# Order of late products, value copies and expert gathers in a two-block transformer kernel

## The chip, the core and the metric

The kernel runs on one core of a Trainium2 chip, in float32 throughout. The metric is the device time of one execution in microseconds (us). Matmuls of full precision are made of three passes: an operand is split into a high half in the reduced float32r format and a low half that holds the rest, and high x high, low x high and high x low are added up in PSUM. `split3` issues these three matmuls.

## The reference

Two blocks run one after the other on 512 tokens of width 1024. The change touches only the first. Cut to what matters:

```python
mod_x = silu(c) @ w_mod + b_mod                     # 6 x 1024 columns; mod_c for the context
px = split(modulate(rms_norm(x, norm1), sh1, sc1) @ w_in)      # 512 tokens, 8 chunks of 512 columns
pc = split(modulate(rms_norm(ctx, norm1), csh1, csc1) @ w_in)  # 256 context tokens
x = x + gt1 * (concat([neighbourhood_attention(...), hgrn2_mixer(...)]) @ w_out)
# peer_ffn, per block of 128 tokens t:
q = (t @ wq)                                        # 8 heads x 2 x 128
s = einsum(q, sub_keys)                             # 128 scores each
s1, i1 = top_k(s[:, :, 0], 16); s2, i2 = top_k(s[:, :, 1], 16)
top, pos = top_k(s1[:, None] + s2[None, :], 16)     # idx: 16 experts of 16384 per head
g = softmax(top); a = gelu(einsum(u[idx], t))
out = einsum(g * a, v[idx])
x = x + gt2 * out
```

The second block (stick-breaking and latent attention) is not touched.

## The kernel before

Phases follow each other, each a block of programs, one per engine, that wait on semaphores.

**Projection (`phase_project`, some 293 us).** The weight `w_in` comes as 32 pieces of 512 KB, in the order of `PIECE_ORDER`: `in0`, `in1`, `in2`, `in6`, `in4`, `in5`, `in3`, `in7`, four pieces each, so `at["in6"]` is 12, `at["in7"]` is 28 and `f_last` is 23. SP loads piece p + 3 into one of three buffers (`piece`), ScalarE makes its high half (`high`) once TensorE has finished piece p - 2, VectorE its low half (`low`), and TensorE multiplies 24 matmuls of 512 columns, and for pieces with context 24 more of 256. In each step p of its loop VectorE did: `low(p + 2)`; silu products; from piece 20 and 24 on `forget_gates`; at steps 25 and 27 `context_scan` and `context_keys` of one direction; and last the late products of `late_at(p)`. There are 56 of these (`late_mod`): each multiplies and sums a 128x1024 piece of modulation weight with a row of silu(c). Their loads (`late_load`) go through two slots, in SP's queue behind piece p + 3: load n waits until product n - 2 is done. `late_at` spread them over steps 2 to 24, two or three each. SP also copies v from `vnat` to the windows `vw` with 32 small DMAs; from step 12 to 19 it issued four in each.

**Mixer (`phase_mix`).** Attention and the recurrence, to some 560 us. Not touched.

**Experts (`phase_peer`).** After the output product come 72 groups g = 4 to 75 of 256 columns: eight of the query product (4 to 11), then 64 of the dense product with `u` over all experts for 384 tokens. Buffers alternate; ScalarE makes the high half of group g + 2 after group g, and GpSimd subtracts for the low half `u_low` up to group 43, VectorE from 44 (`SPREAD_AT`) on. TensorE scores unit u of 16 at the start of group `unit_step(u)`: 6, 8, 10, 12, 14, 16, 18, 20, 23, 25, 27, 29, 32, 34, 36, 38; VectorE selects the top experts (`select`). Units 0 to 3 belong to the last 128 tokens (`SELF`), which get no dense product: their 128 experts per token are gathered row by row. `row_numbers`, behind unit 4's selection, gives the indices. GpSimd gathers row n of `u` for each token (`rows_by_index`, 512 KB) into a ring of five, and VectorE multiplies and sums it (`dot`). Gather n waits for dot n - 5. `pick_step(n)` is the group at which GpSimd issues gather n, `dot_step(n)` the one at which VectorE has dot n in its queue, ahead of that group's selection and behind `low_u`. On GpSimd the gathers of a group came behind its subtraction. Groups 44 to 67 also carry `batch` and `spread`, which lay the gates out over experts. SP spills each gelu tile to memory (`gelu_up`), and ScalarE's gelu waits until its buffer of four is free. Behind group 75 the down product starts, over 64 groups, with one row of `v` gathered some twice a group.

Of the kernel before, what the change touches and what calls it, by code (L numbers as in the profile page):

```python
# [26 lines left out]
ROWS, GW = 8, 64  # L27
NCB, QB, KB = 4, 16, 32
# [78 lines left out]
def phase_project(k):  # L107
    nc, ps = k.nc, k.ps
    with ExitStack() as ctx:
# [90 lines left out]

        LATE_FIRST, LATE_PIECES, MOVES = 2, 23, 8

        def late_at(p):

            first, end = (min(max(q - LATE_FIRST, 0), LATE_PIECES) * LATE // LATE_PIECES for q in (p, p + 1))
            return range(first, end)

# [6 lines left out]
        def _(sp):  # L214
# [39 lines left out]
            for p in range(NP):  # L254
                if p + RAW1 < NP:
                    piece(p + RAW1)
                for n in late_at(p):
                    late_load(n)
                if p == at["in6"]:
                    sp.wait_ge(evac, v_last)  # L260
                if at["in6"] <= p < at["in6"] + MOVES:
                    first = (p - at["in6"]) * NCB * ROWS // MOVES
                    for c, r in (divmod(x, ROWS) for x in range(first, first + NCB * ROWS // MOVES)):
                        k0 = min(max(QB * c - KB // 4, 0), GW - KB)
                        sp.dma_start(k.vw[KB * (r % 4):KB * (r % 4) + KB, 2 * c + r // 4, :],
                                     vnat[GW * (r % 2) + k0:GW * (r % 2) + k0 + KB, r // 2, :]).then_inc(moved, 16)
            sp.wait_ge(late_used, LATE)
# [16 lines left out]
        def _(dve):  # L284
# [47 lines left out]
            def low(p):  # L332
                dve.wait_ge(raw_hi, p + 1)
                dve.tensor_tensor(lows[:, p % 2, :], raw_of(p), highs[:, p % 2, :].bitcast(F32), ALU.subtract)\
                   .then_inc(raw_split, 1)
# [4 lines left out]
            h_lows(ctxT, hc_high, hc_low, 1, KT)  # L340
            low(2)
            dve.wait_ge(sg_c, 2)
# [40 lines left out]
            for p in range(NP):  # L383
                if 2 < p + 2 < NP:
                    low(p + 2)
# [13 lines left out]
                if p == f_last + 1:  # L399
                    forget_gates(1)  # L400
                if p in (f_last + 2, f_last + 4):
                    context_scan((p - f_last) // 2 - 1)
                    context_keys((p - f_last) // 2 - 1)
                for x in late_at(p):
                    late_mod(x)

        @block.scalar
        def _(act):
# [32 lines left out]
            for s, (y, h) in enumerate(((k.xT, h_high), (ctxT, hc_high))):  # L441
                for t in range(KT):
                    act.wait_ge(scaled, KT * s + t + 1)
                    act.activation(h[:, t, :], y[:, t, :], ACT.Identity, scale=a1[:, t, s:s + 1],
                                   bias=m1[:, t, s:s + 1]).then_inc(modulated, 1)
            high(2)
            act.wait_ge(rows_in, 16)
            act.activation(row_gate, c_row, ACT.Sigmoid).then_inc(sg_c, 1)
            n = 0
            for p in range(NP):  # L450
                if 2 < p + 2 < NP:
                    high(p + 2)
# [569 lines left out]


def pick_step(n):

    if n < 44:
        return PICK_AT + (SPREAD_AT - PICK_AT) * n // 44
    if n < 106:
        return SPREAD_AT + BATCHES // EXPERT_TILES * (n - 44) // 62
    return GROUPS - 8 + 8 * (n - 106) // 22  # L1030


def dot_step(n):

    return pick_step(n) + 1

# [14 lines left out]
def phase_peer(k):  # L1051
# [9 lines left out]
    with ExitStack() as ctx:  # L1061
# [150 lines left out]
        def _(pool):  # L1212
# [12 lines left out]

            for x in range(WQ_G + U_G):
                if x + OUT_G < SPREAD_AT:
                    pool.wait_ge(u_hi, PIECES_BEFORE + x + 1)
                    pool.tensor_tensor(u_low[:, x % 2], u_raw[x % 2][:], u_high[:, x % 2].bitcast(F32),  # L1229
                                       ALU.subtract).then_inc(u_split, 1)  # L1230
                for n in picks_at[x + OUT_G]:
                    if n == 0:
                        pool.wait_ge(indexed, 1)
                    rows_by_index(n, k.dram["peer_u"], n)
            for q in range(U_G):
# [1148 lines left out]
```

## Time and profile before

| | us |
|---|---|
| runs, median of 3 (lowest, highest) | 2502.55 (2501.47, 2510.34) |
| the profiled execution | 2501.47 |
| its span | 2499.7 |
| TensorE busy, share of the span | 2338.4, 94% |
| VectorE busy | 1766.7, 71% |
| ScalarE busy | 912.7, 37% |
| GpSimd busy | 622.3, 25% |

In the profile PE is TensorE, PEld its weight loads, DVE is VectorE, ACT ScalarE, POOL GpSimd and SP the queue that issues DMAs; times are us from the start of the span, unless marked ns. L1046 to L1048 are the three passes of `split3`. A row of a timeline gives start, duration, engine, line, operation, what is written and read, and in brackets the idle time of the engine before it and who ended it. A row of the table by stages gives the stretch, its length, busy time and number of instructions of PE, PEld, DVE, ACT and POOL (or of PE alone), the granted clock of TensorE as a share of 2.4 GHz, the mean share of the 16 DMA engines and GB/s. A DMA row ends with KB each and the median us from issue to landing.

### The profile page before, as it was taken

To read this page: it belongs to the slowest core of one execution; us is meant where nothing else is said; L and a number is where in the kernel's file an instruction comes from. 1 tells how busy PE (TensorE), PEld (TensorE's weight loads), DVE (VectorE), ACT (ScalarE), POOL (GpSimd) and SP (SyncE) were. 2 spreads that over 40 slices of the span, in tenths; PEclk is the share of its full clock that TensorE was granted. 3 is DMA by queue.
4 is the path that set the end of the run, shared out by engine and by line. 5 is a ranking of instruction groups with operands and counts; after the bars stand their busy time and mean duration, and the time that the engine had idled before them with its cause. 6 is when DMAs were issued, how large, how long until landed. Compare 5 with 4: busy or idle time off the path is not lost. (4 is left out here: it accounts for less than half of the span.)

```text
span 2499.7 us, 31738 instructions
## 1 busy us (share of the span) xinstructions
PE 2338.4 (94%) x12435; PEld 2039.9 (82%) x12435; DVE 1766.7 (71%) x3152; ACT 912.7 (37%) x1192; POOL 622.3 (25%) x350
## 2 busy tenths in 40 slices
PE   7999897978998999999999799999999899999997
PEld 2888676754898999999999799999999576567775
DVE  6555676743589999999986687878786656654543
ACT  4222233322232333455552233333333434456323
POOL 0000032301346767523334333333330000000000
PEclk9999898989999999999999899999999999999999
DMA  6677300002236777788889999999994322112231
GB/s 245 207 238 236 142 1 1 1 34 84 89 114 219 248 238 239 269 312 314 337 312 376 322 351 353 356 360 353 347 355 146 98 84 64 43 44 67 68 93 68
DMA packets 178245, 489.22 MB, mean 196 GB/s; under 512 B 13712, under 2 KB 80400, under 8 KB 166576
## 3 DMA queue, kind: packets, MB, share of 16 engines
q1 hardware_dynamic: 141232, 352.95, 41.8%
q0 software_dynamic: 36864, 134.23, 13.9%
q8 instruction: 99, 1.62, 0.3%
q14 instruction: 50, 0.41, 0.0%
HBM read 432.60 MB, written 52.43 MB: 194 GB/s over the span
## 5 line engine op out<-in xcount | busy, mean ns | idle before, releaser
L1046 PE MATMUL ps<-h_high,u_high 128*128 128x384 f32 (+1 forms) x1152 | 403.2, 350 | 30.4 <-POOL u_low L1229 20.6
L1047 PE MATMUL ps<-h_low,u_high 128*128 128x384 f32 (+1 forms) x1152 | 395.4, 343 | 0.0
L1048 PE MATMUL ps<-h_high,u_low 128*128 128x384 f32 (+1 forms) x1152 | 395.3, 343 | 0.0
L1046 PE MATMUL ps<-w_high,v_high 128*128 128x384 f32 x1024 | 343.4, 335 | 17.6 <-DVE w_low L1612 17.6
L1048 PE MATMUL ps<-w_high,v_low 128*128 128x384 f32 x1024 | 342.6, 335 | 0.0
L1047 PE MATMUL ps<-w_low,v_high 128*128 128x384 f32 x1024 | 342.6, 335 | 0.0
L1046 PE MATMUL ps<-h_high,w_high 128*128 128x512 f32 x568 | 231.0, 407 | 24.6 <-DVE h_low L2208 10.9
L1046 PEld LDWEIGHTS ps<-h_high,u_high 128*128 128x128 f32 x1152 | 218.9, 190 | 41.6 <-POOL u_low L1229 23.4
L1416 ACT ACTIVATE v_high<-v_raw 128x2048 fp32r<-128x2048 f32 x64 | 122.6, 1916 | 351.2 <-PE ps L1048 351.2
L1596 DVE TENSOR_TENSOR v_low<-v_raw,v_high 128x2048 fp32r<-128x2048 f32 x64 | 146.7, 2293 | 115.1 <-ACT v_high L1416 115.1
L1047 PE MATMUL ps<-h_low,w_high 128*128 128x512 f32 x568 | 224.2, 395 | 0.0
L1048 PE MATMUL ps<-h_high,w_low 128*128 128x512 f32 x568 | 223.8, 394 | 0.0
L1047 PEld LDWEIGHTS ps<-h_low,u_high 128*128 128x128 f32 x1152 | 219.1, 190 | 4.6
L1048 PEld LDWEIGHTS ps<-h_high,u_low 128*128 128x128 f32 x1152 | 218.7, 190 | 5.2
L1222 POOL DMA_INDIRECT mixT<-in_peer_v,row_index x102 | 145.8, 1429 | 264.2 <-DVE row_sum L1589 233.3
L1046 PEld LDWEIGHTS ps<-w_high,v_high 128*128 128x128 f32 x1024 | 192.7, 188 | 17.9 <-issue 17.9
L1222 POOL DMA_INDIRECT mixT<-in_peer_u,row_index x103 | 144.0, 1398 | 253.2 <-DVE row_dot L1541 224.6
L1047 PEld LDWEIGHTS ps<-w_low,v_high 128*128 128x128 f32 x1024 | 192.8, 188 | 0.0
L1048 PEld LDWEIGHTS ps<-w_high,v_low 128*128 128x128 f32 x1024 | 192.6, 188 | 0.0
L1408 ACT ACTIVATE gelu<-ps 128x384 f32<-128x384 f32 x128 | 63.4, 497 | 330.9 <-PE ps L1048 176.4
L2097 DVE TENSOR_TENSOR w_low<-w_raw,w_high 128x1024 fp32r<-128x1024 f32 x70 | 85.8, 1225 | 120.7 <-ACT w_high L1971 120.6
L1046 PEld LDWEIGHTS ps<-h_high,w_high 128*128 128x128 f32 x568 | 108.3, 191 | 59.6 <-issue 16.9
(405 smaller groups left out, 4587.4 us busy)
## 6 DMA issues: line engine op xcount, KB each, us to landing
v_raw<-in_peer_v SPq DMA_DIRECT2D x64, 1024.0 KB, 6.8
w_raw<-in_w SPq DMA_DIRECT2D x100, 512.0 KB, 3.6
u_first<-in_uT SPq DMA_DIRECT2D x32, 1024.0 KB, 6.1
u_second<-in_uT SPq DMA_DIRECT2D x32, 1024.0 KB, 6.4
xT<-in_late_w SPq DMA_DIRECT2D x56, 512.0 KB, 4.4
gelu_up<-gelu SPq DMA_DIRECT2D x128, 192.0 KB, 7.0
gates<-gates_sb SPq DMA_DIRECT2D x12, 2048.0 KB, 12.7
weighted<-gelu_up SPq DMA_DIRECT2D x64, 384.0 KB, 6.8
```

The costliest lines, as they stand in the source:

```text
L1046: pe.matmul(out, wh, mh, start=start, stop=False)
L1047: pe.matmul(out, wh, ml, start=False, stop=False)
L1048: return pe.matmul(out, wl, mh, start=False, stop=stop)
L1222: pool.indirect_dma_start(out=row_of(total), out_offset=None, in_=table, in_offset=bass.IndirectOffsetOnAxis(ap=row_no[:, n:n + 1], axis=0))\
L1408: act.activation(gel[:, x % 4, :], ps[:, x % 4, 0:DENSE], ACT.Gelu).then_inc(u_ev, 1)
L1416: act.activation(v_high[:, g % 2], v_raw[:, g % 2], ACT.Copy).then_inc(v_hi, 1)
L1596: dve.tensor_tensor(v_low[:, g % 2], v_raw[:, g % 2], v_high[:, g % 2].bitcast(F32), ALU.subtract)\
L2097: dve.tensor_tensor(wlo[:, i % SPLITS, :], raw[:, i % RAWS, :], whi[:, i % SPLITS, :].bitcast(F32), ALU.subtract).then_inc(w_low, 1)
```

## The change

In the projection the late products are spread over pieces 0 to 26 (27 pieces) instead of 2 to 24, and VectorE has them at the head of each step, ahead of `low(p + 2)`, not at its end; `low(2)` and `high(2)` move into step 0. The context scans come at steps 25 and 26. The 32 copies of v are issued all in step 12. In the experts' phase GpSimd issues the gathers of a group ahead of its subtraction. 36 gathers fall to groups 16 to 43 (before 44), 64 to 44 to 67 (before 62) and 28 to 68 to 75 (before 22); the dots of the first 36 come two groups behind their gather, the others one, as before.

```diff
@@ phase_project
-        LATE_FIRST, LATE_PIECES, MOVES = 2, 23, 8
+        late_pieces = at["in7"] - 1
 
         def late_at(p):
 
-            first, end = (min(max(q - LATE_FIRST, 0), LATE_PIECES) * LATE // LATE_PIECES for q in (p, p + 1))
-            return range(first, end)
+            return range(min(p, late_pieces) * LATE // late_pieces, min(p + 1, late_pieces) * LATE // late_pieces)
@@ SP
-                if at["in6"] <= p < at["in6"] + MOVES:
-                    first = (p - at["in6"]) * NCB * ROWS // MOVES
-                    for c, r in (divmod(x, ROWS) for x in range(first, first + NCB * ROWS // MOVES)):
+                    for c in range(NCB):
                         k0 = min(max(QB * c - KB // 4, 0), GW - KB)
-                        sp.dma_start(k.vw[KB * (r % 4):KB * (r % 4) + KB, 2 * c + r // 4, :],
-                                     vnat[GW * (r % 2) + k0:GW * (r % 2) + k0 + KB, r // 2, :]).then_inc(moved, 16)
+                        for r in range(ROWS):
+                            sp.dma_start(k.vw[KB * (r % 4):KB * (r % 4) + KB, 2 * c + r // 4, :],
+                                         vnat[GW * (r % 2) + k0:GW * (r % 2) + k0 + KB, r // 2, :]).then_inc(moved, 16)
@@ VectorE
             h_lows(ctxT, hc_high, hc_low, 1, KT)
-            low(2)
             dve.wait_ge(sg_c, 2)
...
             for p in range(NP):
-                if 2 < p + 2 < NP:
+                for x in late_at(p):
+                    late_mod(x)
+                if p + 2 < NP:
                     low(p + 2)
...
-                if p in (f_last + 2, f_last + 4):
-                    context_scan((p - f_last) // 2 - 1)
-                    context_keys((p - f_last) // 2 - 1)
-                for x in late_at(p):
-                    late_mod(x)
+                if f_last + 1 < p <= f_last + 3:
+                    context_scan(p - f_last - 2)
+                    context_keys(p - f_last - 2)
@@ ScalarE
-            high(2)
             act.wait_ge(rows_in, 16)
             act.activation(row_gate, c_row, ACT.Sigmoid).then_inc(sg_c, 1)
             n = 0
             for p in range(NP):
-                if 2 < p + 2 < NP:
+                if p + 2 < NP:
                     high(p + 2)
@@ experts
 def pick_step(n):
 
-    if n < 44:
-        return PICK_AT + (SPREAD_AT - PICK_AT) * n // 44
-    if n < 106:
-        return SPREAD_AT + BATCHES // EXPERT_TILES * (n - 44) // 62
-    return GROUPS - 8 + 8 * (n - 106) // 22
+    return PICK_AT + 7 * n // 9 if n < 36 else SPREAD_AT + 3 * (n - 36) // 8 if n < 100 else 68 + 2 * (n - 100) // 7
 
 def dot_step(n):
 
-    return pick_step(n) + 1
+    return pick_step(n) + (2 if n < 36 else 1)
@@ GpSimd
             for x in range(WQ_G + U_G):
+                for n in picks_at[x + OUT_G]:
+                    if n == 0:
+                        pool.wait_ge(indexed, 1)
+                    rows_by_index(n, k.dram["peer_u"], n)
                 if x + OUT_G < SPREAD_AT:
                     pool.wait_ge(u_hi, PIECES_BEFORE + x + 1)
                     pool.tensor_tensor(u_low[:, x % 2], u_raw[x % 2][:], u_high[:, x % 2].bitcast(F32),
                                        ALU.subtract).then_inc(u_split, 1)
-                for n in picks_at[x + OUT_G]:
-                    if n == 0:
-                        pool.wait_ge(indexed, 1)
-                    rows_by_index(n, k.dram["peer_u"], n)
```

## Rows read from the trace of the kernel before

**Rows 1.** The table by stages, all engines: selection stretch, last eight groups.

```profile
720.00:1028.00 308.00, 284.25 (x1630) 281.11 (x1629) 297.80 (x845) 103.77 (x118) 206.01 (x79) 0.97 0.70 233
...
1314.00:1380.00 66.00, 64.55 (x371) 63.91 (x369) 41.81 (x51) 16.65 (x19) 25.98 (x19) 1.00 0.99 372
```

**Rows 2.** Timeline of TensorE in the projection, the two gaps.

```profile
65.12 0.50 PE L1046 MATMUL ps<-h_high,w_high 128*128 128x512 f32 x1 [1.65 <-DVE w_low L334]
...
261.39 0.79 PE L1046 MATMUL ps<-h_high,w_high 128*128 128x512 f32 x1 [3.43 <-DVE w_low L334]
```

**Rows 3.** The table by stages for TensorE alone, clock behind gaps.

```profile
244.00:257.90 13.90, 13.90 (x62) 1.00 0.59 187
...
261.40:267.50 6.10, 6.10 (x14) 0.50 0.70 282
...
765.00:771.00 6.00, 6.00 (x23) 0.64 0.81 256
...
860.00:865.00 5.00, 4.78 (x18) 0.66 0.76 212
```

**Rows 4.** Timeline of VectorE, two of the late products.

```profile
88.08 0.08 DVE L350 DVE_READ_ACCUMULATOR2_ANT late_mods<- 128x1 f32 x1
...
91.75 1.23 DVE L350 CUSTOM_DVE_ANT_0 xT<-xT,mixT 128x1024 f32<-128x1024 f32 x1 [2.44 <-DMA xT<-in_late_w]
```

**Rows 5.** Timeline of ScalarE at the copies of v, and after a scoring.

```profile
143.35 2.04 ACT L469 ACTIVATE xT<-ps 128x512 f32<-128x512 f32 x4
...
166.87 1.06 ACT L434 ACTIVATE w_high<-w_raw 128x1024 fp32r<-128x1024 f32 x1 [7.10 <-PE ps L1048]
...
750.71 0.59 ACT L1373 ACTIVATE peer_s<-ps 128x512 f32<-128x512 f32 x1
```

**Rows 6.** The tile vw: its copies on SP's queue, ns min/median/max.

```profile
L265 SPq DMA_DIRECT2D vw<-xT x32: 512/590/1290, 151.3 to 211.3; - x32
```

**Rows 7.** Part 6 of the page, DMA issues: the late loads.

```profile
xT<-in_late_w SPq DMA_DIRECT2D x56, 512.0 KB, 4.4
```

**Rows 8.** Timeline of VectorE, tail of the projection.

```profile
254.02 1.22 DVE L350 CUSTOM_DVE_ANT_0 xT<-xT,hgate 128x1024 f32<-128x1024 f32 x1
...
260.12 1.22 DVE L334 TENSOR_TENSOR w_low<-w_raw,w_high 128x1024 fp32r<-128x1024 f32 x1
...
262.32 1.76 DVE L366 MEMSET xT<- 128x2048 f32 x1 [0.38 <-issue]
...
267.31 1.22 DVE L380 TENSOR_TENSOR u_first<-u_first,xT 128x1024 f32<-128x1024 f32 x1
```

**Rows 9.** Timeline of GpSimd at the row numbers.

```profile
742.57 4.62 POOL L1229 TENSOR_TENSOR u_low<-u_first,u_high 128x2048 fp32r<-128x2048 f32 x1 [4.60 <-ACT u_high L1355]
...
757.96 1.16 POOL L1222 DMA_INDIRECT mixT<-in_peer_u,row_index  x1 [10.77 <-DVE row_index L1535]
```

**Rows 10.** Timeline of TensorE, selection stretch.

```profile
730.78 1.05 PE L1260 MATMUL ps<-peer_keysT,peer_q 128*128 128x128 f32 x8
...
748.32 1.05 PE L1260 MATMUL ps<-peer_keysT,peer_q 128*128 128x128 f32 x8
...
764.95 0.69 PE L1046 MATMUL ps<-h_high,u_high 128*128 128x384 f32 x1 [7.24 <-POOL u_low L1229]
```

**Rows 11.** Timeline of VectorE, selections of units 3 and 4.

```profile
720.66 0.20 DVE L1482 CAST peer_indf<-peer_ind 128x64 f32<-128x64 uint32 x1
...
738.04 0.86 DVE L1469 MAX8 peer_val<-peer_s 128x8 f32<-128x128 f32 x4
...
743.24 4.00 DVE L1482 CAST peer_indf<-peer_ind 128x64 f32<-128x64 uint32 x1
...
755.04 1.28 DVE L1514 TENSOR_REDUCE peer_sel<-peer_pick 128x32 f32<-128x512 f32 x2
```

**Rows 12.** The table by stages for TensorE alone, last groups.

```profile
1340.00:1352.00 12.00, 12.00 (x71) 1.00 1.02 413
...
1352.00:1360.00 8.00, 6.59 (x38) 1.00 0.71 223
```

## The prediction

> **What bounds the kernel.** The page gives a span of 2499.7 us against 2501.47 us for the whole execution. The three runs have a median of 2502.55, 0.04% above it, so the sum below starts from 2501.47. TensorE is busy for 94% of the span, so I read the table by stages [rows 1] and then each gap in TensorE's timeline, to see who ends it. Three stretches matter for the edits. In the first projection the matmuls run without a gap but for two places, both ended by VectorE's low half of a weight piece: 1.65 us before piece 2 and 3.43 us before piece 27 [rows 2]. The selection stretch (groups 16 to 43 and the head of 44) has 284.25 us of matmuls in 308, so 23.8 us idle, and its gaps end on GpSimd's subtraction [rows 1]. In groups 68 to 75 TensorE is nearly full, but the DMA engines are too (share 0.99) [rows 1].
>
> An idle stretch costs more than itself. After the gap of 3.43 us the granted clock is 0.50 for 6.10 us (the 1.2 GHz level), which loses 3.05 us; after the one of 7.24 us it is 0.64 on average over 6 us, which loses 2.2 [rows 3]. I charge 2.6, their mean, to each new gap above 5 us. In the selection stretch three windows like that of 860 to 865 (5 us at 0.66, 1.7 lost; the others begin at 1000 and 1025) bring the loss to 2.2 + 3 x 1.7 = 7.3 us [rows 3].
>
> **The change, part by part.**
>
> *Late products ahead of the low half, from piece 0.* Before, `low(2)` ran straight after the context rows. Now VectorE's queue has in between the gate product of 128x1024, about 1.2 us as a late product of that size, and products 0 and 1 (1.23 us in the row; back to back each starts 1.15 after the last) [rows 4]: 3.5 us. Their loads are issued once the token rows are lowered, and land while the eight context rows are worked. So TensorE starts piece 2 at 68.6 instead of 65.12 [rows 2], and the gap of now 5.2 us brings the slow clock, 2.6. The next pieces are safe: a load lands 3.7 us after its slot is free (88.08 to 91.75, [rows 4]), so two products and their loads make a round of some 5 us. A piece of 24 matmuls takes 5.4 us (62 in 13.9 us, [rows 3]), one with context, 24 more of half the width, over 8. That ScalarE swaps `high(2)` and the sigmoid costs nothing: VectorE comes later than both. Term: **+6.1** (3.5 if the clock holds, 7 if a round is late once). A gain is excluded, as the queue only gets longer.
>
> *The 32 copies of v issued at once.* SP waits until the token rows of v are copied, 143.35 + 2.04 = 145.4 [rows 5], and then issues 32 instead of 4. One takes 0.59 us in the median (0.51 to 1.29, [rows 6]), 19.3 us at 0.60: SP is busy until 164.7. Queued behind are piece 16 and late loads 26 to 28. For those waits VectorE's product 26, and behind that, in the new order, `low(15)`, which TensorE needs when piece 14 ends, at 166.87 [rows 5]. Walk: piece 16 is issued by 165.3; load 26 takes 4.4 us from there [rows 7], and 0.2 in the queue: 169.9; product 26 to 171.1; load 28 needs that slot and lands at 174.8; product to 175.95; `low(15)` to 177.2. Idle 10.3 us, then the slow clock. Piece 16 lands in time for its own use, and the later pieces have over 8 us each to catch up. Term: **+12.9**. Bounds: at the shortest issue, 0.51, the burst is 3 us shorter (+9.9); if a quarter of the copies took the longest, 1.29, it is 5.6 us longer (+18.5).
>
> [...]
>
> *The tail of the late products, and the scans at 25 and 26.* Before, products 53 to 55 (from 254.02, right after the gates) stood ahead of `low(27)` (260.12), and the scan and keys of direction 0 (262.32 to 268.5, 6.2 us) ahead of `low(28)`, which was then just in time [rows 8]. Now only products 51 and 52 are ahead of `low(27)`: 254.0 + 2.3 + 1.2 = 257.5, before piece 26 ends at 258.0. That gap goes: -3.4 - 3.05 = -6.5. Then come one silu product and the scan (259.1 to 265.3), products 53 and 54 (to 267.6); load 55 waits for the slot of 53 (266.5), lands at 270.2, product to 271.3, `low(28)` to 272.5. Piece 27 ends at 258.0 + 5.4 = 263.4: idle 9.0, slow clock 2.6, +11.6. `low(29)`, behind scan 1 (the same without its memset of 1.8: 4.4 us), is ready at 279.8, before the slowed piece 28 ends at 280.5. Term: **+5.1** (-1 if the loads run ahead of my walk, +8 if `low(29)` is late too).
>
> *Gathers ahead of the subtraction on GpSimd.* Before, `u_low` of group 16 ran at 742.57 and GpSimd then waited until 757.96 for the row numbers [rows 9]; so group 17 was 7.24 us late [rows 10]. Now that wait stands ahead of group 16's `u_low`. VectorE has one thing less in its way: a cast that took 0.20 us in unit 3 took 4.00 in unit 4, while that subtraction ran [rows 9, 11]; without it the numbers are there 3.8 us sooner, at 754.1. Two gathers (2.4) and the subtraction (4.6): group 16 starts at 761.2 instead of 749.4, where its scores end (748.32 + 1.05, [rows 10]). Idle 11.8 in place of 7.24.
>
> *Fewer gathers and dots in the selection, dots two groups behind.* Two scorings lie 17.54 us apart (730.78 and 748.32): 1.05 and two groups of 8.25 [rows 10]. For a unit scored at s, the scores are copied at s + 3.0 (750.71 + 0.59, [rows 5]). The selection takes 14.5 (738.04 to 756.3, less 3.8 of the cast, [rows 11]) and 1 more where a subtraction gets in its way; two dots 2.3, a gather or two 2.8, `u_low` 4.6: s + 28.2. TensorE wants group g + 3 at s + 1.05 + 24.75 = s + 25.8, or at s + 26.9 where another scoring lies between. So each of units 6 to 14, whose first dots now gate the gathers of g + 3, can cost 0 to 2.5; walked one by one they give 9.4. Unit 15 is worse: gather 32 (group 40) waits for dot 27 (group 39), behind the whole last selection: about s + 26.7 against s + 17.6, idle 9.1, and 2.2 of slow clock. Then 0.3 at the first one-hots, where 3.1 us go. Sum: 11.8 + 9.4 + 9.1 + 0.3 + clock 4.4 = 35.0 against 23.8 + 7.3 = 31.1. Term: **+3.9**. The 9 dots fewer (10.4 us of VectorE) are in this walk. Bounds: -17 if nothing after the first wait stays, +12 if half of the nine small gaps also drop the clock.
>
> *64 instead of 62 rows beside the spreading* (groups 44 to 67): the two more dots, 2.3 us of VectorE in 24 groups, lie beside TensorE's work, which has no gap there. If VectorE had no room they would cost 2.3.
>
> *28 instead of 22 rows in groups 68 to 75.* Six more of 0.524 MB. The engines are full at 413 GB/s in 1340 to 1352; in 1352 to 1360 a share of 0.29 of 8 us is free, 2.3 us [rows 12]. 6 x 0.524 MB at 413 GB/s are 7.6 us, less 2.3 is 5.3. VectorE's `u_low` stands behind the dots, and the spills that ScalarE's gelu waits for share the engines, so I put it on the path. Term: **+5.3** (0 to 9).
>
> Sum: 6.1 + 12.9 + 5.1 + 3.9 + 5.3 = 33.3; 2501.47 + 33.3 = **2535 us**. Mixer, down product and second block are untouched.
>
> **Rivals.** (A) The burst is short or hidden: without 12.9 it is 2522. For it: nothing but the queue's own issue holds SP there; against it: the copies took 0.6 us in fours. It decides below 0.28 us an issue, as `low(15)` needs the burst over by 154.4. [...] (B) The selection runs free: only the first wait stays, 14 us instead of 31.1, which is -17.1 in place of +3.9. The total is 33.3 - 21.0 = +12.3, 2514: not slower by what a measurement can tell (0.5%, 12.5 us). The mechanism is VectorE's relief; it decides if selection, dots, gathers and subtraction end under s + 25.8. For it: VectorE is busy for 297.8 of 308 us there [rows 1] and loses 10 us of work; against it: the tighter pairing of gathers and dots. (C) The waits feed each other: each late `u_low` delays the next load and selection, small gaps drop the clock, and the full DMA engines delay the down stage: +12 for 3.9, and 9 + 4 for 5.3, 2551. (D) VectorE's relief is half of (B): -8 in place of +3.9, 2523.
>
> **Chances.** Forecast 0.57 (2524 to 2546), A 0.12, B 0.07, C 0.14, D 0.10. From 2515 to 2554 leaves out B and the far end of C, about 0.15. Slower by over 0.5% (above 2515): 0.90; within: B and a little of A, 0.07; faster: 0.03, if B comes with a hidden burst.
>
> **What would show it.** Gaps of TensorE: 5 us before piece 2, 10 before piece 15, none before 27, 9 before 28, each followed by a clock of 0.5; the 32 copies in a row on SP for 19 us; group 16 some 12 us late, group 40 some 9; the dots of groups 68 to 75 waiting on DMA, and the down stage starting 33 us later. It is wrong if the copies issue faster when nothing stands between them, or if the selection's gaps are far fewer or more.

## The result and the profile after

The changed kernel takes 2543.35 us (median of 4 runs, 2541.76 to 2547.04) against 2502.01 us (4 runs, 2499.51 to 2510.34) on the same chip: a ratio of 1.0162, 95% interval 1.0135 to 1.0188. It is slower, as forecast, and the median lies in the range (2515 to 2554). Its profiled execution took 2537.28 us with a span of 2535.5. That is 35.8 us more than the profiled execution before, where the sum of the prediction was 33.3. The medians rose by 41.3 us; the four runs without a profile were 4 to 10 us above the profiled one, which the traces can't explain, as there is one trace. So the sum is 2.5 us short of the profiled execution and 8 us short of the medians. Times of single stretches, here and below, are those of the profiled executions; ratios and medians are of all runs.

I cut both traces at four places that exist in each: the first matmul of the mixer, the first one-hots matmul (group 44), the first matmul of the down stage, and the end.

| stretch, us | before | after | difference | predicted |
|---|---|---|---|---|
| start to mixer | 293.57 | 317.12 | +23.55 | +24.1 |
| mixer to first one-hots | 730.51 | 738.94 | +8.4 | +5.6 (the 3.9 of the selection, and 1.7 of slow clock of before that lies behind this cut) |
| first one-hots to down stage | 373.50 | 377.17 | +3.7 | +3.6 (5.3 less that 1.7) |
| down stage to the end | 1102.12 | 1102.27 | +0.2 | 0 |

The second stretch holds the mixer, which has the same program in both. TensorE first reads a tile of `u_high` behind it, in the query product; before, and then after:

```profile
611.90 0.77 PE L1046 MATMUL ps<-h_high,u_high 128*128 128x512 f32 x1 [7.25 <-DVE h_low L1454]
```

```profile
634.10 0.77 PE L1037 MATMUL ps<-h_high,u_high 128*128 128x512 f32 x1 [7.25 <-DVE h_low L1445]
```

Up to there the changed kernel took 1.3 us less (317.0 against 318.3), which no edit explains, and from there to the first one-hots 9.8 us more (422.0 against 412.2). So the edits cost 9.8 us here, and 8.4 in the table is that less some luck.

**The projection.** The gaps of TensorE after, against the 1.65 and 3.43 us of [rows 2]:

```profile
68.50 0.80 PE L1037 MATMUL ps<-h_high,w_high 128*128 128x512 f32 x1 [5.23 <-DVE w_low L332]
...
184.12 0.79 PE L1037 MATMUL ps<-w_high,h_high 128*128 128x512 f32 x1 [12.61 <-DVE w_low L332]
...
290.55 0.79 PE L1037 MATMUL ps<-h_high,w_high 128*128 128x512 f32 x1 [7.94 <-DVE w_low L332]
```

They stand before pieces 2, 15 and 28, and none before piece 27. The middle one is the burst. SP's queue and then VectorE's:

```profile
150.16 21.10 SPq L263 DMA_DIRECT2D vw<-xT  x32
171.30 0.58 SPq L238 DMA_DIRECT2D w_raw<-in_w  x1
171.93 6.33 SPq L245 DMA_DIRECT2D xT<-in_late_w  x3
```

```profile
176.66 1.23 DVE L347 CUSTOM_DVE_ANT_0 xT<-xT,mixT 128x1024 f32<-128x1024 f32 x1 [19.06 <-DMA xT<-in_late_w]
...
181.69 1.23 DVE L347 CUSTOM_DVE_ANT_0 xT<-xT,mixT 128x1024 f32<-128x1024 f32 x1 [2.58 <-DMA xT<-in_late_w]
...
182.84 1.22 DVE L332 TENSOR_TENSOR w_low<-w_raw,w_high 128x1024 fp32r<-128x1024 f32 x1
```

Read them in this order: 32 copies for 21.1 us, then the late loads; product 26 waits 19.06 us for its load, and the low half that TensorE wants stands two products behind it. The slow clock behind the gaps (TensorE alone; time, busy, granted clock, DMA share, GB/s):

```profile
68.40:74.40 6.00, 5.90 (x20) 0.75 0.83 276
184.00:190.00 6.00, 5.88 (x19) 0.72 0.83 266
290.50:296.50 6.00, 5.95 (x14) 0.50 0.44 158
```

**The selection stretch.** TensorE after, three of the ten gaps, where [rows 10] had 7.24 for the first:

```profile
783.37 0.69 PE L1037 MATMUL ps<-h_high,u_high 128*128 128x384 f32 x1 [11.76 <-POOL u_low L1224]
...
851.06 0.44 PE L1037 MATMUL ps<-h_high,u_high 128*128 128x384 f32 x1 [2.51 <-POOL u_low L1224]
...
1019.93 0.69 PE L1037 MATMUL ps<-h_high,u_high 128*128 128x384 f32 x1 [8.90 <-POOL u_low L1224]
```

The first is the wait for the row numbers, now ahead of the subtraction of group 16; the last is the gather that waits for a dot behind the last selection. Between them lie eight of 0.28 to 2.71 us, 12.7 in sum. GpSimd at the first and at the last, and VectorE's cast of [rows 11], which took 4.00 us beside a subtraction and now takes 0.20:

```profile
776.38 1.16 POOL L1213 DMA_INDIRECT mixT<-in_peer_u,row_index  x1 [16.17 <-DVE row_index L1526]
...
778.81 4.51 POOL L1224 TENSOR_TENSOR u_low<-u_first,u_high 128x2048 fp32r<-128x2048 f32 x1
...
1013.51 1.69 POOL L1213 DMA_INDIRECT mixT<-in_peer_u,row_index  x1 [9.65 <-DVE row_dot L1532]
```

```profile
765.48 0.20 DVE L1473 CAST peer_indf<-peer_ind 128x64 f32<-128x64 uint32 x1
```

VectorE, which was busy for 297.8 of 308 us there before [rows 1], now stands idle at times, waiting for scores (ScalarE copies them) from a TensorE that is late itself. The longest such wait, and its busy time from the first dots to group 43 (window, length, busy, clock of TensorE, DMA share, GB/s):

```profile
805.34 0.87 DVE L1460 MAX8 peer_val<-peer_s 128x8 f32<-128x128 f32 x4 [9.38 <-ACT peer_s L1364]
```

```profile
778.00:1027.00 249.00, 228.93 (x693) 0.95 0.67 217
```

**Groups 68 to 75 and the down stage**, the counterpart of the second row of [rows 1]: all engines over 66 us, then TensorE at the start of the down stage (it was 17.62 us idle there before).

```profile
1349.00:1415.00 66.00, 63.62 (x355) 62.66 (x353) 44.14 (x58) 16.23 (x17) 32.45 (x24) 0.97 1.01 388
```

```profile
1433.23 0.66 PE L1037 MATMUL ps<-w_high,v_high 128*128 128x384 f32 x1 [18.33 <-DVE w_low L1603]
```

### The profile page after: what moved, and what is told of

Same layout as the page of the kernel before. It is cut to its first block and busy times, and to the rows that moved or that the text cites. A ratio compares the mean times of both kernels' runs of the same rounds, so it can differ in the third digit from the quotient of the medians.

```text
span 2535.5 us, 31738 instructions
## 1 busy us (share of the span) xinstructions
PE 2340.6 (92%) x12435; PEld 2041.6 (81%) x12435; DVE 1758.0 (69%) x3152; ACT 912.2 (36%) x1192; POOL 620.9 (24%) x350
## 5 line engine op out<-in xcount | busy, mean ns | idle before, releaser
L1037 PE MATMUL ps<-h_high,u_high 128*128 128x384 f32 (+1 forms) x1152 | 403.2, 350 | 44.0 <-POOL u_low L1224 33.3
## 6 DMA issues: line engine op xcount, KB each, us to landing
gates<-gates_sb SPq DMA_DIRECT2D x12, 2048.0 KB, 12.6
```

The source lines that it names most:

```text
L1037: pe.matmul(out, wh, mh, start=start, stop=False)
```

## The experiments

Twelve kernels, in the order in which they ran. "Before +" and "after +" say which kernel was edited. Each ratio is to runs of the kernel before on the same chip, as the chips differ a little. Mixer, one-hots and down are the times in the profiled execution at which TensorE reaches the three cuts.

| kernel | profiled, us | median, us | ratio to before (95%) | mixer | one-hots | down |
|---|---|---|---|---|---|---|
| before | 2501.47 | | 1 | 293.57 | 1024.08 | 1397.58 |
| after | 2537.28 | 2543.35 | 1.0162 (1.0135 to 1.0188) | 317.12 | 1056.06 | 1433.23 |
| burst_alone | 2516.36 | 2516.66 | 1.0043 (1.0028 to 1.0058) | 308.49 | 1038.58 | 1411.88 |
| burst_undone | 2528.11 | 2529.09 | 1.0095 (1.0078 to 1.0112) | 301.91 | 1042.92 | 1421.58 |
| low_ahead | 2534.00 | 2535.38 | 1.0127 (1.0110 to 1.0144) | 311.74 | 1052.55 | 1430.47 |
| head_undone | 2546.24 | 2546.90 | 1.0165 (1.0148 to 1.0182) | 321.22 | 1064.85 | 1441.70 |
| experts_alone | 2517.49 | 2517.71 | 1.0055 (1.0040 to 1.0071) | 294.25 | 1036.06 | 1413.89 |
| pool_order | 2507.84 | 2503.96 | 1.0000 (0.9984 to 1.0017) | 293.89 | 1030.52 | 1400.99 |
| steps_alone | 2507.19 | 2511.61 | 1.0026 (1.0009 to 1.0043) | 293.10 | 1026.24 | 1404.51 |
| dots_one_behind | 2528.64 | 2526.34 | 1.0082 (1.0052 to 1.0113) | 318.70 | 1043.65 | 1422.04 |
| last_rows_22 | 2543.66 | 2541.89 | 1.0154 (1.0135 to 1.0172) | 317.63 | 1058.38 | 1437.29 |
| last_products_later | 2511.87 | 2501.57 | 0.9992 (0.9981 to 1.0003) | 292.72 | 1029.59 | 1405.17 |
| best_a | 2492.01 | 2497.35 | 0.9981 (0.9971 to 0.9991) | 291.67 | 1012.07 | 1389.62 |
| burst_on_gpsimd | 2523.18 | 2525.21 | 1.0085 (1.0063 to 1.0108) | 302.57 | 1043.20 | 1420.38 |

A caution for reading it: from the down stage to the end, where all fourteen kernels run the same instructions, they take 1100.6 to 1105.0 us. So a difference of some 4 us in one profiled total says little; I go by the cuts and the gaps, and by the ratios for the total.

**burst_alone** (before + the burst):

```diff
-                if at["in6"] <= p < at["in6"] + MOVES:
-                    ... (four copies a step)
+                    for c in range(NCB):
+                        ... (all 32 in step 12)
```

> The kernel before with one part of the change, the 32 copies of v in one block; the late products stay behind the low halves, as before. Theory (the queue behind the burst is what costs): SP starts the burst at 151.3 as it started the first four copies before, and at 0.60 to 0.66 us a copy ends near 171.5; load 26 lands near 177, product 28 ends near 184, and the low half of piece 16, which stands behind it, comes near 185 where TensorE wants it at 175: a gap of about 10 us before piece 16, with a slow clock behind it, 2514 us in the profiled execution, +12.5. Rival (the burst costs only because the change also put the late products ahead of the low half): no new gap over 2 us, 2501 to 2504 us.

```profile
185.87 0.79 PE L1045 MATMUL ps<-h_high,w_high 128*128 128x512 f32 x1 [10.88 <-DVE w_low L333]
```

The theory held: 10.88 us before piece 16 (175.0 to 185.9), mixer 14.9 us later. The burst costs with the old order too, one piece later. The gap of 3.43 us of [rows 2] stayed here as 2.89, with 2.70 before the next piece.

**burst_undone** (after + the copies spread over eight steps; the diff above the other way round).

> The changed kernel with the copies of v spread over eight steps again, everything else of the change kept. Theory (the terms are separate and add up): the gap of 12.6 us before piece 15 falls below 2 us, the gaps before pieces 2 and 28 stay at 5.2 and 8, the mixer starts near 302.5 instead of 317.1, and the profiled execution is near 2522.5 us, 15 less than 2537.3. Rival (the late products are simply too many for their place, and the next wait takes over what the burst leaves): a gap of 5 us or more stays before pieces 15 to 17 or the one before piece 28 grows, and less than 8 us come back, 2530 us or more.

The mixer starts 15.2 us earlier than in the changed kernel, and no gap is left between pieces 2 and 28, which still have 5.19 and 7.86 us. In the projection the terms add up. At the down stage 11.7 of the 15.2 us are left, and 9.2 at the end: the rest went in stretches whose program is the same. The ratio fell from 1.0162 to 1.0095, which is some 17 us.

**low_ahead** (after + in each step the low half ahead of the late products):

```diff
+                if p + 2 < NP:
+                    low(p + 2)
                 for x in late_at(p):
                     late_mod(x)
-                if p + 2 < NP:
-                    low(p + 2)
```

> The changed kernel with the late products of a step behind the low half of that step, as before, but burst, step numbers and scans as changed. Theory: the head gap falls from 5.2 to about 2.9 (the gate product alone stands ahead), the gap before piece 15 is gone, but the low half of piece 16 stands behind product 28 and comes near 180 where it is wanted near 175.6, so about 4.4 us come back there; the gap before piece 28 falls from 7.9 to about 3 and one of about 3 before piece 29 may come. Profiled execution near 2522 us. Rival (the order of late product and low half does not matter, as the same work stands ahead of the next low half): within 4 us of 2537.

```profile
182.85 0.79 PE L1037 MATMUL ps<-h_high,w_high 128*128 128x512 f32 x1 [6.84 <-DVE w_low L332]
...
290.59 0.79 PE L1037 MATMUL ps<-h_high,w_high 128*128 128x512 f32 x1 [4.54 <-DVE w_low L332]
```

The gaps came where the theory had them, but larger: 2.93, 6.84 (before piece 16), 4.22 and 4.54 (before 28 and 29), 18.5 in sum against 25.8 in the changed kernel. The mixer starts 5.4 us earlier, where the theory had some 15 in the total. The profiled total fell by 3.3, which would be the rival's case, but the ratio fell from 1.0162 to 1.0127, some 9 us. So neither was right: the order is worth some 5 to 9 us. Turning the order round moves the wait to the next low half and shortens it; it does not take it away, as the same products stand ahead of that one.

**head_undone** (after + `low(2)` and `high(2)` ahead of the gate product, as before).

> The changed kernel with the low half of piece 2 (and its high half) ahead of the gate product again. Theory (terms separate): the gap before piece 2 falls from 5.2 to the 1.65 of the kernel before and the clock stays up, the gaps before pieces 15 and 28 stay at 12.6 and 8, the mixer starts near 311.5 instead of 317.1, profiled execution near 2531.5 us. Rival (what is late is the chain of late loads, which does not move with TensorE, so that the gap before piece 15 grows by what the head wins): gap before piece 15 near 16 us, mixer still near 317, 2537 us.

```profile
76.14 0.80 PE L1039 MATMUL ps<-h_high,w_high 128*128 128x512 f32 x1 [4.98 <-DVE w_low L332]
...
188.16 0.80 PE L1039 MATMUL ps<-w_high,h_high 128*128 128x512 f32 x1 [13.43 <-DVE w_low L332]
```

```profile
71.38 1.23 DVE L348 CUSTOM_DVE_ANT_0 xT<-xT,mixT 128x1024 f32<-128x1024 f32 x1 [2.46 <-DMA xT<-in_late_w]
73.72 1.23 DVE L348 CUSTOM_DVE_ANT_0 xT<-xT,mixT 128x1024 f32<-128x1024 f32 x1 [1.10 <-DMA xT<-in_late_w]
...
74.87 1.22 DVE L332 TENSOR_TENSOR w_low<-w_raw,w_high 128x1024 fp32r<-128x1024 f32 x1
```

The theory fell, and the rival was right in kind, though not in place. Piece 2 came in time (1.67 us), but piece 3 was 4.98 us late: its low half stands behind products 2 and 3, whose loads land at 71.4 and 73.7. The mixer starts 4.1 us later than in the changed kernel. So the loss at the head is not that of one low half, but of every low half that stands behind products which wait for their loads. In low_ahead the loads run from step 0 too, but the low halves stand ahead of the products: 2.93 us before piece 2 and no gap before piece 3. Before, the products began two steps later.

**experts_alone** (before + the new steps of gathers and dots + GpSimd's new order).

> The kernel before with the second half of the change alone: the new steps for gathers and dots and the gathers ahead of the subtraction on GpSimd; the projection is as before. Theory (the two halves do not touch each other): the gaps before groups 16 and 40 are 11.8 and 8.9 us, the nine small ones sum to about 12.7, the down stage starts 12 us later than before (near 1409.5), profiled execution near 2513.5 us, +12. Rival (part of it came from the projection being late, as transfers met otherwise): a down stage within 8 us of before, 2509 us or less.

The theory held for the gaps: 11.78, 8.92 and 12.1 us of small ones. The down stage starts 16.3 us later than before, 4 more than the theory had (0.7 of it are there at the mixer already). The first half of the change costs 23.6 us at the mixer in the changed kernel and this half 16 in its own total, together 4 more than the whole (35.8): the size of the scatter.

**pool_order** (before + the gathers of a step ahead of its subtraction, nothing else).

> The kernel before with one edit: the gathers of a step ahead of its subtraction on GpSimd; steps of gathers and dots as before. Theory (GpSimd's order sets both the wait for the row numbers and the small gaps): 11.8 us before group 16 in place of 7.24 before group 17, and each later gap behind a selection larger by one or two gathers of 1.2 to 1.4 us, some 1.4 x 9 = 12.6, so +17 us, 2518 in the profiled execution. Rival (only the wait for the row numbers is moved, the later subtractions have slack): +4.5 us, 2506.

```profile
763.07 0.69 PE L1046 MATMUL ps<-h_high,u_high 128*128 128x384 f32 x1 [11.77 <-POOL u_low L1233]
...
860.31 0.69 PE L1046 MATMUL ps<-h_high,u_high 128*128 128x384 f32 x1 [5.02 <-POOL u_low L1233]
```

The rival was right: the first gap is 11.77 us in place of 7.24 and the others are 15.7 in sum (13.4 before, and 3.1 at the one-hots, which are gone here). From the first matmul on `u_high` (613.8) to the one-hots it takes 416.7 us, 4.5 more than before, just the 4.5 of the rival; the next stretch gives 3.0 back, and the ratio is 1.0000 (0.9984 to 1.0017). So the order on GpSimd moves the wait, and by itself costs some 4 us at most.

**steps_alone** (before + the new `pick_step` and `dot_step`, GpSimd's old order).

> The kernel before with the new steps of gathers and dots, the subtraction still ahead of the gathers on GpSimd. Theory (VectorE's relief is real, and the order on GpSimd is what cost it): the gap of 7.24 us stays, the small ones, 13.6 us before, fall below 5, and the one before group 40 is nil, as its subtraction no longer stands behind gather 32; -8 us in the selection, +2 in the last groups: 2495 in the profiled execution. Rival (dots two groups behind and the last gather are the cost, in either order): gap of 8 us or more before group 40 or 41, 2505 us or more.

```profile
997.96 0.69 PE L1042 MATMUL ps<-h_high,u_high 128*128 128x384 f32 x1 [8.88 <-POOL u_low L1225]
```

The theory fell and the rival was right: the gap of 8.9 us stays in either order, and the ratio is 1.0026. The relief of VectorE is not there either. Table of VectorE from the first dots to group 43, of before and then of this kernel (window, length, busy, then clock of TensorE, DMA share, GB/s):

```profile
758.00:1013.00 255.00, 249.95 (x727) 0.97 0.72 238
```

```profile
759.00:1008.00 249.00, 242.80 (x688) 0.95 0.67 218
```

In both it is never idle for more than 0.9 us at a time. So in these two kernels it looks as if VectorE set the pace of that stretch, and the small gaps that TensorE's rows put down to GpSimd's subtraction were its echo. In the changed kernel that is not so throughout, as its rows above show. Groups of VectorE's instructions in the two windows, by shape (busy, mean ns of one): of before,

```profile
L1541 DVE CUSTOM_DVE_ANT_0 mixT<-mixT,h_by_token 128x1024 f32<-128x1024 f32 x35 | 54.5, 1596 | 0.3
L1502 DVE TENSOR_SCALAR peer_half<-peer_pos 128x32 uint32<-128x32 uint32 x11 | 19.4, 1763 | 0.4
L1482 DVE CAST peer_indf<-peer_ind 128x64 f32<-128x64 uint32 x11 | 7.8, 709 | 0.4
```

and of steps_alone:

```profile
L1537 DVE CUSTOM_DVE_ANT_0 mixT<-mixT,h_by_token 128x1024 f32<-128x1024 f32 x28 | 50.2, 1827 | 0.3
L1498 DVE TENSOR_SCALAR peer_half<-peer_pos 128x32 uint32<-128x32 uint32 x11 | 23.2, 2112 | 0.4
L1478 DVE CAST peer_indf<-peer_ind 128x64 f32<-128x64 uint32 x11 | 10.1, 915 | 0.4
```

A dot takes 1.22 us alone, and some take 5.5. With the other tile that dots use (8 and 6 of them), 43 dots were 68.6 us and 34 are 61.9: 6.7 us saved, where 9 fewer should have saved 11. One such dot beside GpSimd, first VectorE and then GpSimd, in the changed kernel:

```profile
1015.45 5.50 DVE L1532 CUSTOM_DVE_ANT_0 mixT<-mixT,h_by_token 128x1024 f32<-128x1024 f32 x1
```

```profile
1015.22 4.66 POOL L1224 TENSOR_TENSOR u_low<-u_first,u_high 128x2048 fp32r<-128x2048 f32 x1
```

GpSimd's subtraction runs to 1019.88, and the dot ends 1.07 us later, about its own length. By the Trainium skill (SBUF — State Buffer, section "Who interferes with whom") a VectorE instruction with two SBUF inputs and a GpSimd instruction that reads SBUF share a port pair under a lock, and the later one is blocked until the first is finished. These two rows agree. In the fourteen traces 48 dots began while such a subtraction ran, and every one ended 1.08 or 1.09 us behind it. The casts and `peer_half` operations that did so ended 0.04 to 0.06 us behind it, while each MAX8 and FIND_INDEX8 beside it took its usual 0.27 to 0.43. So little of the relief is left: the dots gave back 4.3 us of their 11, `peer_half` took 3.8 more and the casts 2.3 more, 10.4 in sum. No run took GpSimd's subtractions away, so that this alone makes the difference is an inference from these rows.

**dots_one_behind** (after + `dot_step` = `pick_step` + 1 for all):

```diff
-    return pick_step(n) + (2 if n < 36 else 1)
+    return pick_step(n) + 1
```

> The changed kernel with the dots one group behind their gathers in the selection stretch too, in place of two. Theory: dot 27 then stands ahead of the last selection, gather 32 does not wait for it, and the gap of 8.9 us before group 40 falls below 3, while the small ones stay at about 12.7 in sum: 2527 us in the profiled execution, 10 less than 2537.3. Rival (a dot one group behind waits for its own gather and holds up the selection behind it on VectorE, so that the waits move): small gaps of over 18 us in sum, 2534 us or more.

The theory held: after the first gap none is over 2.51 us, seven in all with 10.6 us in sum, and from mixer to one-hots 724.95 us, 14.0 less than in the changed kernel and 5.6 less than before. With the dots one group behind, the new steps and the new order on GpSimd would have been a gain in the selection. VectorE has the same dots to do here as in the changed kernel, so what fell was waiting, and not work.

**last_rows_22** (after + 22 rows in the last eight groups, 70 beside the spreading).

> The changed kernel with 22 rows in the last eight groups, as before, and the six more rows beside the spreading (70 in place of 64). From the first one-hots to the down stage TensorE took 373.3 and 373.5 us in two kernels with the old steps, and 376.9 to 378.7 in six with the new ones. Theory (the six rows of 0.524 MB in groups 68 to 75 are what costs, as the DMA engines are full there): this stretch falls back to 373 to 374 us, and the profiled execution to about 2533. Rival (they are hidden, and the difference comes from elsewhere): the stretch stays at 377 us, 2537.

The rival was right on the total: from one-hots to the down stage it took 378.9 us. The wait before the down stage did fall, from 18.33 to 15.91 us:

```profile
1437.29 0.66 PE L1037 MATMUL ps<-w_high,v_high 128*128 128x384 f32 x1 [15.91 <-DVE w_low L1603]
```

but three gaps at one-hots matmuls (1.01, 0.91 and 0.40 us) came, which the changed kernel doesn't have. The ratios, 1.0154 and 1.0162, can't be told apart either. So the place of the six rows decides where the time is lost, and not how much. What the slower stretches share is the number of rows left for it: 84 in the kernels that took 370.5 to 375.6 us (before, burst_alone, pool_order, last_products_later), 92 in the ten others that took 376.9 to 378.9. No run has another number of rows, so that it is the cause is likely, and not shown.

**last_products_later** (before + VectorE's order in the tail):

```diff
-                if p in (f_last + 2, f_last + 4):
-                    context_scan((p - f_last) // 2 - 1)
-                    context_keys((p - f_last) // 2 - 1)
-                for x in late_at(p):
+                if p in (f_last + 3, f_last + 4):
+                    context_scan(p - f_last - 3)
+                    context_keys(p - f_last - 3)
+                for x in late_at(p - 1 if p == 25 else NP if p == 24 else p):
```

> The kernel before with VectorE's order mended in the tail of the projection: products 53 to 55 behind the low half of piece 27 in place of ahead of it, and the scan of direction 0 behind the low half of piece 28. Theory: the gap of 3.43 us before piece 27 goes and with it the slow clock behind it (3.05), and at most 1.5 us come back before piece 29: the mixer starts 5 us earlier, near 288.5, 2496.5 in the profiled execution. Rival (piece 29, whose load is queued behind late load 55 on SP, comes late): a new gap of 3 us or more before piece 28 or 29, and no gain.

```profile
264.35 0.50 PE L1046 MATMUL ps<-h_high,w_high 128*128 128x512 f32 x1 [0.89 <-DVE w_low L334]
...
272.80 0.50 PE L1046 MATMUL ps<-h_high,w_high 128*128 128x512 f32 x1 [2.70 <-DVE w_low L334]
```

The theory fell: 3.6 us came back before pieces 28 and 29, for the 3.43 that went; only 0.85 us is left at the mixer. It looks as if the tail was bound by how much VectorE has to do there, and not by the order. The profiled total is 10 us worse, mostly from a stretch from mixer to one-hots of 736.9 us whose program is that of before (730.5), with a gap of 5.03 us where before had 0.25; the 12 runs have a ratio of 0.9992.

**best_a** (before + that tail + fewer gathers in the selection with dots one group behind + first gathers at step 17):

```diff
-    if n < 44:
-        return PICK_AT + (SPREAD_AT - PICK_AT) * n // 44
-    ...
-        return SPREAD_AT + BATCHES // EXPERT_TILES * (n - 44) // 62
+    if n < 36:
+        return max(PICK_AT + 1, PICK_AT + 7 * n // 9)
+    ...
+        return SPREAD_AT + BATCHES // EXPERT_TILES * (n - 36) // 70
```

> The kernel before with three edits: the tail of the projection as in the run last_products_later; 36 gathers in place of 44 in the selection stretch, each dot one group behind its gather, 22 rows in the last eight groups; and the first gathers at step 17, behind the subtraction of group 17, so that the wait for the row numbers holds up no subtraction that is due. Theory: 5 us from the projection, the gap of 7.24 us and its slow clock (2.2) go, and the small gaps shrink a little as VectorE has 8 dots less: mixer to first one-hots 717 to 722 us in place of 730.5, 2486 us in the profiled execution. Rival (VectorE, which had no idle time from 758 to 1013 in the kernel before, sets the pace of the whole stretch, and what is saved in one gap comes back in later ones, also as operations stretched beside GpSimd's subtractions): mixer to first one-hots over 725 us, 2493 or more.

The theory held for the selection (720.4 us from mixer to one-hots, 10.1 less than before) and fell for the projection (1.9 us in place of 5), and 4.1 us went again in the next stretch, which has 92 rows. The first gap is 2.61 us in place of 7.24:

```profile
765.91 0.69 PE L1046 MATMUL ps<-h_high,u_high 128*128 128x384 f32 x1 [2.61 <-POOL u_low L1229]
```

The ratio is 0.9981 (0.9971 to 0.9991): about 5 us faster than the kernel before, and the fastest of all that ran. VectorE has 8 dots less (9.8 us at 1.22) ahead of group 44 and is never idle from the first dots to the last selection there, which fits the reading that it sets the pace once nothing starves it.

**burst_on_gpsimd** (after + the same 32 copies in one block, issued from GpSimd):

```diff
-                if p == at["in6"]:
-                    sp.wait_ge(evac, v_last)
-                    ...
-                            sp.dma_start(k.vw[...], vnat[...]).then_inc(moved, 16)
+            pool.wait_ge(evac, v_last)
+            ...
+                    pool.dma_start(k.vw[...], vnat[...]).then_inc(moved, 16)
```

> The changed kernel with the same 32 copies in one block, but issued from GpSimd, which has nothing else to do until the mixer (its first operation there is at 317 us). The same bytes move at about the same time; only the queue that issues them is another. Theory (the gap of 12.6 us before piece 15 is SP's time to issue, 32 x 0.66 us, with piece 16 and late loads 26 to 28 behind it): no gap over 2 us before pieces 15 to 17, the mixer starts near 302.5 us, profiled execution 2523 to 2529 us, as with the copies spread (2528.1). Rival (the 32 transfers themselves crowd the DMA engines, and the late loads and pieces land late): a gap of 5 us or more before piece 15 or 16 stays, with late loads that take over 6 us to land, mixer after 309 us.

```profile
151.22 15.87 POOL L277 DMA_DIRECT2D vw<-xT  x32 [149.28 <-ACT xT L464]
```

The theory held. GpSimd issued the 32 in 15.9 us while SP went on with the late loads, and no gap came between pieces 2 and 28. The mixer starts at 302.57, as with the copies spread (301.91). Same bytes, same time, another queue: what cost was SP's time to issue and what stood behind it, not the transfers. One late load took 9.0 us to land here (5.6 at most in the changed kernel), so the transfers do crowd the engines a little. VectorE waited 3.28 us for that one, but TensorE did not stand still for it.

## Why the prediction came out as it did

**Late products ahead of the low half, +6.1.** Measured: 3.58 us more idle before piece 2 (predicted 3.5) and a clock of 0.75 for 5.9 us behind it, 1.5 in place of 2.6. The size is right, but the reason given, this one low half behind three operations, is only half of it: head_undone shows that with it moved away the next one is late by 4.98 us. The prediction has the next pieces safe, as a round of two products takes some 5 us and a piece 5.4. That held only because TensorE itself began piece 2 3.6 us late and ran it at a slow clock; where it began in time, the next low half was the late one.

**The burst, +12.9.** Measured: 12.61 us idle (predicted 10.3) and 0.72 for 5.9 us, 1.6; 14.2 in sum, and 15.2 by burst_undone at the mixer. Of the 2.3 us more of idle time, 1.8 come from the issue: from one copy of the block to the next it is 0.66 us (21.1 over 32), with the longest issue at 1.14, where the median of one is 0.59 as before [rows 6]. The step is the right one, shown from both sides, by burst_undone and by burst_on_gpsimd. Rival A needed less than 0.28 us an issue. Its row of 0.59 us an issue was the right price.

**The tail, +5.1.** Measured: the gap before piece 27 is gone as forecast, and the one before piece 28 is 7.94 us (9.0), with product 55 waiting 2.54 us for its load as in the walk. `low(29)` was in time. Over the whole projection the idle time rose by 20.7 us (19.4 predicted: 3.5, 10.3, 9.0 less 3.4) and the clock took 2.9 (4.75 predicted), 23.6 in sum: two small misses that cancel.

**The selection, +3.9.** The sizes of the two large gaps were right (11.76 for 11.8, 8.90 for 9.1). The term was too small all the same: from the first matmul on `u_high` to the one-hots the growth is 9.8 us where the sum had 5.6, and 9.7 to 13.0 in the six other kernels with these steps and this order. Two parts of it were mis-sized. The small gaps took 12.7 us where the walk had 9.4. And the sum charged slow clock behind the two large gaps alone, 4.4 us, while it had counted windows behind small gaps too for the kernel before, 7.3. Measured, the gaps grew from 23.8 to 33.3 us, and 0.3 us is left for the clock and all else, where the sum had -1.2 for the clock.

The walk took each unit by itself against TensorE's need, with 1 us for a subtraction in VectorE's way. The runs show two things in its place. A dot, a cast or a `peer_half` operation that meets a subtraction waits for all the rest of it, up to 4.4 us (a dot of 5.65 in place of 1.22); in that way most of the relief of 9 dots, for which Rival B stood, was given back in steps_alone. And the waits form a ring: TensorE waits for GpSimd's subtraction, that one stands behind a gather which waits for VectorE's indices or dot, and VectorE waits for TensorE's scores (9.38 us once). dots_one_behind opens the ring at one place, and 14.0 us go. Where the chance of a few operations meeting decides, a gap of 0.25 us can become 5.03 (last_products_later) and one of 2.83 can become 5.02 (pool_order), so the term can't be told to better than some 5 us.

**Groups 68 to 75, +5.3, and nothing beside the spreading.** From the first one-hots to the down stage the growth is 3.7 us (3.6 predicted), and 3.4 to 5.4 in the nine other kernels with 92 rows. But the split was wrong. The DMA engines were full for the whole 66 us (share 1.01, [rows 1] had 0.99), as forecast, but TensorE stood still there for only 0.9 us more; 0.7 came in the wait before the down stage, 1.1 at the one-hots, and 0.9 lies in no gap of TensorE. last_rows_22 then shows that the six rows cost as much beside the spreading, where I had charged nothing, naming 2.3 us if VectorE had no room. What stays open is what stops the one-hots matmuls; the profile puts those gaps down to issue, and no run took the rows away.

**The outcome among the rivals.** The total came out as the forecast's case. A, B and D fell: the burst was neither short nor hidden, and nothing is left of VectorE's relief in the changed kernel. What C describes, waits that feed each other, is there, as a selection 4.2 us worse than the sum, where C had 8; of its delay of the down stage 0.7 us came. That the total is right to 2.5 us in the profiled execution is in part luck: the clock of the projection was put 1.9 too high and the mixer, without an edit, ran 1.3 faster, and both hide part of the miss in the selection. By the medians the sum is 8 us short. In the six other kernels with the same selection the stretch from mixer to one-hots took 1.7 to 4.7 us longer than in the profiled execution of the changed kernel, so that one is likely a quick one of its kind.

## What to carry to other kernels

SP issued its DMAs one after the other (32 copies in 21.1 us), so a block of small DMAs costs its count times its issue time to everything behind it: look up what is queued behind, and give the block to an engine that has nothing to do there (here 14.6 us of the mixer's start). When an engine waits in small gaps for a second one, look whether a third is never idle; then its work is likely to set the pace, and only less of it helps (best_a). If the third is idle at times too, the waits form a ring, and one edge taken out can be worth more than all the work saved (14.0 us in dots_one_behind). A low half, a dot or a gather that is moved out of the way is only a gain if what stood ahead of it does not stand ahead of the next one.

## What the runs showed of the hardware

- A copy of v within SBUF took SP 0.59 us in the median to issue, in fours and in a block. In the block one followed the other every 0.66 us on average; the longest took 1.14 and 1.17 (two kernels), and 1.29 in fours before. GpSimd took 0.50.
- A dot of 128x1024 on VectorE takes 1.22 us, and 5.50 when it begins 0.23 us after a GpSimd subtraction of 4.66; a cast of 0.20 took 4.00 in that case. In all fourteen traces each of the 48 dots, 110 casts and 153 `peer_half` operations that began beside a subtraction ended behind it, and no MAX8 or FIND_INDEX8 was held up.
- After a gap of 12.6 us TensorE's granted clock averaged 0.72 over the next 6 us, after one of 7.9 us 0.50. The longer gap was followed by the shorter time at the lower level (1.2 GHz); so a fixed charge for a gap is only good to about 1.5 us.
- The same instructions, from the down stage to the end, took 1100.6 to 1105.0 us in fourteen profiled executions.
